# One product over 128 rows in place of two, with its other 64 rows copied in by DMA

### What does this kernel compute?

```python
sa = einsum("bhvk,bhk->bhv", s, -kk_t)
s = s * w_t + sa[..., None] * (kk_t * a_t) + v_t[..., None] * k_t
y = einsum("bhvk,bhk->bhv", s, r_t)
```

### What does the change do?

The first set of R, with Z and S, is removed. For every step but the first, R becomes one set over all 128 rows. For that the missing halves are brought into place by DMA on SP's queue: `z_rows(n)` copies the Z columns of chunk n into the free half of `GHT` (four DMAs, after `n0_ready`, one or two steps ahead), and `s_rows(n)` copies the state into the half of `VU` that U will overwrite later (four DMAs, after `s_ready`, in the step itself, behind the two copies of value rows). Each of the eight copies is 64 rows of four pieces of 64 floats. R waits for both on new semaphores. The wait between the two sets of R goes; that between the two sets of Y stays.

```diff
--- before.py
+++ after.py
@@ -926,10 +926,10 @@
                 crossed = lambda d, h: (d, halves[(h + d) % 2])
                 to_stack = lambda d, h: (h, halves[1 - d])
 
-                def after_straight(n, y):
-
-                    k = sum(1 + with_y(l_, n_) for l_ in range(l + 1) for n_ in range(1, STEPS) if (l_, n_) < (l, n))
-                    pe.wait_ge(ev("straight"), k + 1 + y)
+                def after_straight(n):
+
+                    k = sum(with_y(l_, n_) for l_ in range(l + 1) for n_ in range(1, STEPS) if (l_, n_) < (l, n))
+                    pe.wait_ge(ev("straight"), k + 1)
 
                 def of(tile):
                     return lambda d, cc, h: tile[halves[h], d, cc, :]
@@ -1002,10 +1002,6 @@
                     m, y = n % 2, seq_ and with_y(l, n)
                     if inv:
                         level(1, n + 1)
-                    if n > 0:
-                        pe.wait_ge(ev("s_ready"), (STEPS - 1) * l + n)
-                        small(("R", l, n), tokens(Za, n), of(S[m]), P_SEQ, straight, end=False
-                              ).then_inc(ev("straight"), 1)
                     if inv:
                         doubled(1, n + 1)
                     if pre:
@@ -1019,9 +1015,11 @@
                     if seq_:
                         pe.wait_ge(ev("v_rows"), 32 * (STEPS * l + n + 1))
                         if n > 0:
-                            after_straight(n, 0)
-                        small(("R", l, n), lambda d, cc, h: GHT[n % 3][d][halves[d], h, cc, 0, :],
-                              lambda d, cc, h: VU[d][halves[d], cc, h, :], P_SEQ, straight, begin=n == 0)
+                            pe.wait_ge(ev("z_rows"), 64 * ((STEPS - 1) * l + n))
+                            pe.wait_ge(ev("s_rows"), 64 * ((STEPS - 1) * l + n))
+                        rows_of = lambda d: slice(0, P) if n else halves[d]
+                        small(("R", l, n), lambda d, cc, h: GHT[n % 3][d][rows_of(d), h, cc, 0, :],
+                              lambda d, cc, h: VU[d][rows_of(d), cc, h, :], P_SEQ, straight)
                     if inv:
                         doubled(2, n + 1)
                     if pre:
@@ -1054,7 +1052,7 @@
                         level(5, n + 1)
                     if y:
                         if n > 0:
-                            after_straight(n, 1)
+                            after_straight(n)
                         small(("Y", l, n), lambda d, cc, h: VU[d][:, cc, h, :],
                               lambda d, cc, h: GHT[n % 3][d][:, h, cc, 1, :], P_OUT, straight, begin=n == 0)
                     if inv:
@@ -2682,6 +2680,24 @@
                 load_until(("wout", l, 1))
                 for t in range(4):
                     banks.released(sp, ("vr", l, t))
+
+                def z_rows(n):
+
+                    sp.wait_ge(ev("n0_ready"), 2 * (STEPS * l + n) + 2)
+                    for d in range(2):
+                        t_ = chunk_of(d, n) * CH
+                        for h in range(2):
+                            sp.dma_start(GHT[n % 3][d][halves[1 - d], h, :, 0, :], Za[d][halves[h], :, t_:t_ + CH]
+                                         ).then_inc(ev("z_rows"), 16)
+
+                def s_rows(n):
+
+                    sp.wait_ge(ev("s_ready"), (STEPS - 1) * l + n)
+                    for d in range(2):
+                        for h in range(2):
+                            sp.dma_start(VU[d][halves[1 - d], :, h, :], S[n % 2][halves[h], d]
+                                         ).then_inc(ev("s_rows"), 16)
+
                 for n in range(STEPS):
                     if n:
 
@@ -2689,6 +2705,12 @@
                     for d in range(2):
                         c = chunk_of(d, n)
                         sp.dma_start(VUs[halves[d], d], vrows[halves[c % 2], c // 2, :]).then_inc(ev("v_rows"), 16)
+                    if n:
+                        s_rows(n)
+                    else:
+                        z_rows(1)
+                    if n + 2 < STEPS:
+                        z_rows(n + 2)
 
             def w_out(l):
                 load_until(("wout", l, 2))
```

### What does the profiler show before the change?

One profiled execution on the slowest core, in us unless ns is written; L12 is line 12 of the kernel. 1 busy time (PEld: TensorE's weight loads), 2 busy tenths in 40 slices (PEclk: granted clock), 3 DMA queues, 4 the chain that ended last, 5 costly groups with the idle time before them and its releaser, 6 DMA issues.

```text
span 2403.4 us, 43271 instructions
## 1 busy us (share of the span) xinstructions
PE 2259.8 (94%) x17495; PEld 1713.5 (71%) x17495; DVE 1586.4 (66%) x1885; ACT 1262.4 (53%) x1522; POOL 164.9 (7%) x162
## 2 busy tenths in 40 slices
PE   5999888899999999999788899999999999999997
PEld 2445467746888885556677588888888888888886
DVE  3474556534333332675465489999989898989897
ACT  3341456413222223534464267777777777777775
POOL 0000045300000000000453000000000000000000
PEclk9999989999999999999799899999999999999998
DMA  7222610333232325220003679999999999999997
GB/s 295 70 88 70 241 51 17 114 148 123 88 105 88 101 88 221 71 90 35 11 17 112 255 280 351 357 360 355 358 359 364 341 368 348 369 349 368 343 371 261
DMA packets 237412, 504.63 MB, mean 210 GB/s; under 512 B 9958, under 2 KB 78844, under 8 KB 230236
## 3 DMA queue, kind: packets, MB, share of 16 engines
q1 hardware_dynamic: 235104, 488.44, 57.1%
q10 hardware_dynamic: 2172, 14.20, 1.5%
HBM read 492.12 MB, written 6.29 MB: 207 GB/s over the span
## 4 chain that ended last, share of the span: by engine, by line
PE 90%; DVE 3%; issue 2%; DMA 2%; ACT 1%; POOL 1%; ACTq 0%; SPq 0%; DVEq 0%; POOLq 0%
PE ps L615 18%; PE ps L616 18%; PE ps L617 18%; PE ps L705 11%; PE ps L608 7%; PE ps L919 7%; PE ps L643 2%; PE ps L954 1%; DVE tail L2136 1%; PE ps L1288 1%; PE ps L1075 1%; PE ps L1127 1%; DMA tail<-in_w_out 1%; PE ps L1254 1%; PE ps L1239 1%
## 5 line engine op out<-in xcount | busy, mean ns | idle before, releaser
L2440 DVE TENSOR_TENSOR weight_parts<-front,weight_parts 128x2048 fp32r<-128x2048 f32 x336 | 767.7, 2289 | 85.6 <-ACT weight_parts L1774 81.7
L1774 ACT ACTIVATE weight_parts<-front 128x2048 fp32r<-128x2048 f32 x336 | 643.5, 1919 | 248.1 <-PE ps L617 248.0
L615 PE MATMUL ps<-weight_parts,token_parts 128*128 128x512 f32 x1344 | 534.3, 398 | 1.7 <-issue 1.7
L616 PE MATMUL ps<-weight_parts,token_parts 128*128 128x512 f32 x1344 | 525.1, 391 | 0.0
L617 PE MATMUL ps<-weight_parts,token_parts 128*128 128x512 f32 x1344 | 524.8, 390 | 0.0
L615 PEld LDWEIGHTS ps<-weight_parts,token_parts 128*128 128x128 f32 x1344 | 253.2, 188 | 55.9 <-DVE weight_parts L2440 4.6
L617 PEld LDWEIGHTS ps<-weight_parts,token_parts 128*128 128x128 f32 x1344 | 252.9, 188 | 54.9
L705 PE MATMUL ps<-front,tail 128*128 128x512 f32 (+3 forms) x704 | 282.2, 557 | 6.5 <-ACT front L1455 4.4
L616 PEld LDWEIGHTS ps<-weight_parts,token_parts 128*128 128x128 f32 x1344 | 253.4, 189 | 48.9
L705 PEld LDWEIGHTS ps<-front,tail 128*128 128x128 f32 (+1 forms) x704 | 132.2, 190 | 147.3 <-issue 139.0
L919 PE MATMUL ps<-tail 64*64 64x64 f32 (+1 forms) x6976 | 170.5, 234 | 52.9 <-DVE tail L2136 21.2
(11 more groups left out here) (289 smaller groups left out, 2404.5 us busy)
## 6 DMA issues: line engine op xcount, KB each, us to landing
front<-in_exp_w SPq DMA_DIRECT2D x345, 1024.0 KB, 6.9
tail<-in_ffn_w SPq DMA_DIRECT2D x30, 1024.0 KB, 5.1
tail<-in_ada_w SPq DMA_DIRECT2D x27, 1024.0 KB, 8.6
tail<-in_w_in SPq DMA_DIRECT2D x24, 1024.0 KB, 5.1
front<-in_ada_w SPq DMA_DIRECT2D x21, 1024.0 KB, 11.5
tail<-in_w_out SPq DMA_DIRECT2D x8, 1024.0 KB, 8.1
parked_x<-front ACTq DMA_DIRECT2D x2, 2048.0 KB, 11.1
tail<-front SPq DMA_DIRECT2D x32, 128.0 KB, 2.3
```

What stands on the lines that cost most here:

```text
L615: mm(view, a_hi, b_hi, start=start, stop=False)
L616: mm(view, a_lo, b_hi, start=False, stop=False)
L1774: f_(whi[k % PARTS], at(A_RING2 + (k % RING2) * SLOT2, SLOT2), ACT.Copy).then_inc(cnt["act"].sem, 1)
L2440: ins = v.tensor_tensor(wlo[k % PARTS], at(A_RING2 + (k % RING2) * SLOT2, SLOT2), whi[k % PARTS], ALU.subtract)
```

### How long did it take before?

| | us |
|---|---|
| median of 3 runs | 2400.17 |
| lowest, highest | 2395.78, 2401.64 |
| the profiled execution | 2405.34 |
| its span on the core | 2403.4 |
| chunk stage, layer 0 (312.9 to 469.0) | 156.10 |
| chunk stage, layer 1 (1151.6 to 1310.0) | 158.40 |

### What happened to the run time?

Slower: a run takes 0.88% more time than it did.

The changed kernel takes 2417.92 us (median of four, 2413.49 to 2427.33) against 2399.1 for the kernel before in the same comparison: the medians differ by 18.8 us, and the ratio is 1.0088 [1.0072, 1.0104]. Forecast were 2410 and +10.2, with a range of its own of +3 to +18; the measured time lies at its upper end. Timed once more beside new runs of the kernel before (label e8; median 2399.82 of 7) it gave 2418.98 (2416.52 to 2425.05), +19.2, and 1.0086 [1.006, 1.0112].

A forecast was written before the change was run, and what follows sets the result against it. The TensorE-VectorE chain of waits was taken to bound the chunk stages. 3.3 + 3.9 - 0.5 + 5 - 1.5 = +10.2 on the profiled 2405.3 us, 2410 on the median's scale; own range 2403 to 2418, wider range 2390 to 2430.

The forecast's parts named there:

- What bounds the stage: Chunk stages: TensorE and VectorE alternate in a chain of waits; other products cost only what finds no room beside it.
- Part 1, the merged product: R over 128 rows, between level 2 and doubling 2: 1.71 us where 1.50 is needed, 0.21 past cover each step.
- Part 2, the nominal train: SP's queue before R: two value-row and four state issues, then landing; doubling 2 at 6.5 us; +3.3 in exposed steps.
- rival D: State copies in small pieces are slow to issue, 1.52 us each: some +50, 2460 us; chance 0.05.
- Z copies at nothing: Z copies on SP's queue cost nothing: four in 2.6 us, about halfway through the step, two steps before use.
- Part 3, instruction fetches: DMA queues in the chunk stages: fetches delay some of the longer copy trains; +5 us (0 to 14).
- ten exposed steps: Layer 0's steps 1 to 6, layer 1's steps 5 and 6, and each layer's last step, where R waits for copies.
- Layer 1's steps 1 to 4: No Y there, so SP is free early; the train just fits its cover: -0.5 us for the four.
- the two last steps: Each layer's last step, no inversion left to hide the train: R ends +2.46 and +1.45 us later, +3.9 together.
- -1.5: TensorE's issue idle in the stages: 448 of 7776 products fewer, at most 3.5 us back, taken as -1.5.
- The signs named beforehand: Profile after, if right: R waits for DMA, six issues in about 3.7 us, layer 0's stage about 8 us longer.
- Rival C: TensorE's granted clock falls to 0.9 as steps wait more with less work: 18 us more, 2428; chance 0.10.

The follow-up runs named there:

- e8: The changed kernel again, unaltered, timed and profiled a second time beside new runs of the kernel before; 2418.98 us, 1.0086 [1.006, 1.0112].
- e2: Kernel before with the first set of R (Z times the state) left out and nothing put in its place; 2400.43 us, 0.9997 [0.9978, 1.0016].
- e6: Changed kernel with two state copies a step instead of four, so half of Z times the state is left out; 2402.14 us, 1.0027 [1.001, 1.0043].
- e1: Changed kernel without the copies and R's waits for them; R stays one 128-row set and reads stale rows; 2400.53 us, 0.9995 [0.9975, 1.0014].
- e3: Kernel before with all eight copies a step added into unread rows; ScalarE waits for them before writing U, TensorE doesn't; 2405.06 us, 1.0021 [1.0005, 1.0036].
- e4: Changed kernel with the old first set of R issued before R's wait for the copies, its result overwritten by R; 2420.69 us, 1.0077 [1.005, 1.0104].
- e7: Changed kernel with R moved behind doubling 2 and the second gram; 2410.24 us, 1.0061 [1.0044, 1.0078].

### Why the prediction came out as it did

**What bounds the stage: right.** e2 bears it out: the first products were beside the chain, not on it. They stood in its way by about 0.1 us a step in one step's rows; taken away altogether, 15 us of them, they give -5 to +4.

**Part 1, the merged product: right.** Where R had no wait in e6, at the full clock, doubling 2 came 1.71 after level 2, as forecast: in step 6 at 448.27, where VectorE was done at 448.00 (its row above). In the time it can't be seen: 0.21 a step is 3 us at most, and e1 allows -6 to +3.4.

**Part 2, the nominal train: right.** "I take 0.60 + 0.04 for each" was 0.62 + 0.04; "the last lands at 3.06 + 2.3" was 2.08 to land. Where no fetch came, the last step of layer 0 in e8 ended R 6.62 after the first value-row issue; 6.57 was predicted. That it comes so near is in part luck: 0.06 was taken from the landing to R, where 0.25 was measured, and this makes up for the shorter landing. The upper end of 1.52 an issue (rival D) fell. On the 256-byte pieces the Trainium skill has two rules. "DMA: Bandwidth & Descriptors", Specifications, asks for 512 B; the same page, Why small descriptors are slow (HBM only), says that transfers between places in SBUF do not pay. The trace agrees with the second: a copy of 64 KB in these pieces took 2.1 to land, one of value rows, 128 KB in longer pieces, 2.2 to 2.3.

**Z copies at nothing: right.** Nobody waited for one in either profile. What their traffic costs is not told apart in e3's +1 to +9.

**Part 3, instruction fetches: this step failed in its size.** The prediction put it so: "I expect half of the ten exposed steps to be late by about 1.4, and some of that to fall into room: +5". In e8 the lateness against the nominal train (0.66 for each issue but the last, then 2.09) is 8.9 in those ten steps and 12.3 in all fourteen; in the first profile 9.3 and 12.7, with 13 of 14 late. Layer 1's steps 1 to 4, forecast at -0.5, had 3.4 of it, and came out at +3.1. But in steps 1 and 2 R did not wait for a copy: it began right behind level 2, 1.13 and 0.55 after the last landing, and doubling 2 came as late in e1, which has no copies (7.59 and 7.04 after the state; e8 7.61 and 7.24, before 6.21 and 6.44). There the low clock goes with it (below); only in steps 3 and 4, +0.9, could a late copy count. Why one for every second train was too few lies in rows that were at hand. 34 fetches in 156 us are one in 4.6, not one in 4, but from the first state issue to the last landing the train takes 4.1 without one: it nearly always meets one. The old pair, 2.8 long, had one beside it in 13 of 16, and it hurt in 4. And a train that just fits its cover has no room into which lateness could fall.

Six profiles in which each landing can be told (both of the changed kernel, e3, e4, e6, e7) bear this out. Of 17 trains of state or Z copies with no fetch beside them all were within 0.05 us of nominal. Of 151 with one, 135 were over 0.3 late, by 0.9 in the mean over all 151, at most 2.8. A late train is longer and so meets more fetches; but counted over the nominal length alone, 19 had none, and the two of them that were late (by 2.0 and 2.1) had one within 0.05 us of its end. Either one issue is stretched, as the 1.26 in the chain above, or a landing is late. This is an association in profiles, however regular; no run took the fetches alone away. The Trainium skill, "Runtime: NRT & Kernel Launch", Instruction fetch mechanics, calls the cost of a fetch mostly hidden. That is told of the instruction stream, and TensorE's issue idle did not grow here (60.2 in e8); for a DMA train on the chain the trace differs, by 0.9 a train in the mean.

**Not in the sum: R at half clock in the last two steps.** There TensorE has least to do (12.44 us busy of 17.40 in step 6 of layer 0, 14.79 of 17.30 in step 5), and after the longer wait R ran at half clock in three of four cases. TensorE in layer 1's last step of e8:

```profile
1316.45 1.98 PE L919 MATMUL ps<-tail 128*64 128x64 f32 x32 [3.82 <-DMA tail<-tail]
```

It took 1.98 where 1.15 was counted, as did step 6 of both layers: 0.83 each, 2.5 us. The prediction's term for the two last steps (+3.9) was +4.9 in the rows, this included.

**The sum.** Excess over before from the value-row issue to doubling 2 or the end of R, in the ten exposed steps of e8: 19.0; nominal train 7.2, fetches 8.9, slow R 2.5 make 18.6. Layer 1's steps 1 to 4 add 3.1. Of these 22.1 the stages show 16.5, so 5.6 came back elsewhere in the steps, where -1.5 was taken. It came back in layer 0's steps 1 to 5: 7.4 of excess, 2.3 of growth. e1's stages, 5.3 shorter than before, show the same amount, and e2's are 6.0 shorter; but their times did not fall, and the profiled execution before was 5 us above its median. So whether these 5.6 are a gain of the change or stalls of that one execution stays open. With fetches at 10.0 in place of 5 (8.9, and 1.1 in layer 1's step 4) and the slow R at 2.5, and the rest as forecast, the sum would have been 10.2 + 5.0 + 2.5 = 17.7, against +18.8 and +19.2 in the two comparisons. That is a sum made afterwards, and it has neither the 5.6 nor layer 1's first steps in it.

**The signs named beforehand.** R waits for the DMA in layer 0's steps and both last steps: yes (in the first profile not in layer 0's step 3). Six issues in 3.7: 3.78 (426.69 to 430.47 in e8). 6.5 or more to doubling 2: 7.4 to 8.9. Layer 0's stage 8 longer: 7.5. Layer 1's 2 to 4: wrong, 9.0, of which 3.6 up to level 1 in step 3 (clock, below) and 6.9 in steps 6 and 7. Clock under 0.95 in layer 0's steps: in e8 in one of them. Steps 1 to 5 had 1.00, and step 6 had 0.71; in the first profile step 3 had 0.91 and step 6 0.71.

**Rival C** is thus right in step 6, and has more to it in layer 1: half-clock time of the two stages rose from 17.3 and 38.6 us to 27.6 and 60.7. In steps 6 and 7 the granted clock fell from 1.00 to 0.84 and from 0.94 to 0.75 (windows above); in layer 1 some 2 us of growth stand there behind doubling 2, outside the waits. Layer 1 from its first small product to level 1 in step 3, before, e8 and e1:

```profile
1156.28:1228.46 72.18, 58.85 (x1793) 52.42 (x1793) 40.22 (x80) 41.98 (x100) 37.65 (x34) 0.78 0.06 14
...
1162.72:1238.53 75.81, 62.48 (x1729) 55.63 (x1729) 40.33 (x80) 41.92 (x100) 37.66 (x34) 0.71 0.14 33
...
1153.38:1228.95 75.57, 62.22 (x1729) 55.34 (x1729) 40.33 (x80) 41.99 (x100) 37.65 (x34) 0.71 0.06 14
```

e1, without copies, is 3.4 longer than before at the same clock as e8, which is 3.6 longer. So these 3.6 of layer 1's 9.0 belong, as far as e1 tells, neither to the wait nor to fetches; what took the clock down there stays open. As the cause of the whole loss C does not hold: e1 has 53.9 us at half clock in layer 1 and no loss in its time, and e4 has 47.2 in a stage of 162. Where e3's 5 us sit stays open too.

### What carries over to other kernels?

Before removing work from the busiest engine, ask whether it stands on the chain: here 15 us of TensorE's products were worth 5 us at most, as the chain through VectorE set the step. A DMA put in front of an in-order engine's next link costs issues in a row plus landing, and where its length comes near the distance between instruction fetches, count a lateness for nearly every one, not for half. Shorten the train first, as e6 shows. Bringing such data in one step ahead, or on an engine that has it already, would take the train off the chain; no run here tried that.

### What was not expected of the hardware?

- One 16 KB instruction fetch beside a train of two or four small copies went with a delay of the last by 0.9 us in the mean and up to 2.8 (135 of 151 trains over 0.3); without one the train repeats within 0.05.
- Copies of 64 KB between places in SBUF in 256-byte pieces land in 2.1 us.
- Up to 28 more changes between 64-row and 128-row groups, with 14 merged products in place of 28 (e1), lie within -6 to +3.4 us in all.
